# A two-layer decoder step: two of nine modulation chunks computed inside the second and third norm instead of inside the first up-projection

## The chip, the cores and the metric

The kernel runs on one core of one Trainium2 chip. The metric is the time of one execution on the device, in microseconds (us). All arithmetic is fp32. The core has five engines that run their own instruction streams: TensorE (PE in the profile; its weight loads are PEld), VectorE (DVE), ScalarE (ACT), GpSimd (POOL) and SyncE (SP), which here issues the transfers of the weights. They wait for each other through semaphores. TensorE's clock has two levels, 2.4 GHz and 1.2 GHz; the profile shows the granted one as a share, 1.00 or 0.50.

## The reference, cut to what matters

```python
def trunk_layer(l, x, c, ...):                      # two layers; 512 prompt tokens and 8 x 4 sample tokens
    mod = (silu(c) @ ada_w[l] + ada_b[l]).reshape(B, 9, D)
    sh1, sc1, g1, sh2, sc2, g2, sh3, sc3, g3 = mod  # nine chunks of 1024 features
    u = rmsnorm(x, ng[0]) * (1 + sc1) + sh1
    x = x + 0.5 * g1 * swiglu(u, w_ffn_up[l, 0], w_ffn_down[l, 0])
    u = rmsnorm(x, ng[1]) * (1 + sc2) + sh2
    proj = u @ w_in[l]
    ...                                             # conv, rwkv, pooling, attention; gates; merged
    x = x + g2 * (merged @ w_out[l])
    u = rmsnorm(x, ng[2]) * (1 + sc3) + sh3
    x = x + 0.5 * g3 * swiglu(u, w_ffn_up[l, 1], w_ffn_down[l, 1])
```

The condition vector `c` has nine rows (one for the prompt, eight for the samples), so each chunk of `mod` is a product of 9 rows with a 1024 x 1024 matrix: hardly any arithmetic, but 4 MB of weights, four panels of 1 MB. The chunks are numbered 0 to 8 in the order of the line above: chunk 7 is `sc3`, used in the third norm, and chunk 8 is `g3`, used after the second feed-forward part.

## The kernel before, in words

Activations lie as features on the 128 partitions and 544 tokens along the free dimension, handled as two halves of 272. Weights come in panels of 128 x 2048 (1 MB), through a ring of four slots (`ring`, R = 4). SyncE issues all panel loads in the order of `STAGES`, one layer after the other; before it issues panel n it waits until TensorE has used up panel n - 4 (`part_done`). So at most four panels are loaded ahead, in strict order, and a panel's place in that order decides when it can arrive. Two small loads are tied to a place as well: just before place 3 of the first up-projection SyncE issues the masks (layer 0 only, 854 KB) and the rest of the layer's parameters (1066 KB), L583 and L584.

The feed-forward parts multiply in 2 x 2 blocks by a scheme of seven products (Winograd's form of Strassen's): GpSimd makes four sums of each weight panel (L629 to L634), VectorE four sums of the tokens (`tsum`, the lines `y<-u`), and TensorE does seven products of four matmuls for each of the 22 steps q. An fp32 matmul shows as two records in the profile. The first products are taken out of turn: step 0's first product, then step 1's first product (from step 1's panel, `s1`), then the rest of step 0.

Modulation is interleaved. `modulation` multiplies one panel (8 matmuls, `csil` with `ring`) into PSUM bank 6; when four panels are through, ScalarE copies the result (`copy_modulation`), TensorE turns it with two transposes (`turn_modulation`, L715) and VectorE adds the bias (`keep_modulation`). Chunks 0 and 1 stand at the head of a layer. The 28 panels of chunks 2 to 8 stand in the first up-projection (stage `up0`), behind the steps q that the table `ADA_AT` gives them: one, one, two for each chunk, and one a step for the last. `UP_PLACE` gives the place of each step's own panel among the 50 of the stage.

At a norm TensorE adds the squares over the partitions (`sum_squares`, matmuls `ps<-ws,cst`), ScalarE takes logarithm and exponential, VectorE scales `x` into `u`, ScalarE applies the modulation, and TensorE goes on with the first tiles of `u`.

## Time and profile before

| | |
|---|---|
| median of 3 runs | 3264.64 us (3262.07 to 3265.42) |
| the profiled execution | 3265.99 us, of which span 3264.3 us |
| mean granted clock | 0.989 |
| PE busy | 3181.2 us (97%) |
| DVE, POOL, ACT busy | 1156.8, 856.3, 469.7 us |
| DMA | 335.32 MB, 103 GB/s over the span |
| loads of `w_ada` panels | 72 (36 a layer), 1024 KB each |

The span is the time from the first to the last instruction; 1.7 us lie around it. PE's row says that it is nearly always busy, but its time is not all at full clock, and the places where it does wait are few and the same in both layers: the head of a layer, the norms, and the scans in the middle.

### The profile page before, as it was taken

The page shows a single profiled execution, that of the slowest core. Times are in us where ns is not written, and L with a number is a line of the kernel's source. Part 1 is how long each engine was busy: PE and PEld are TensorE (multiplying, and loading weights), DVE is VectorE, ACT ScalarE, POOL GpSimd, SP SyncE. Part 2 cuts the span into 40 slices and gives each one's busy share as a digit, 9 for nine tenths or more (in the row PEclk, how much of TensorE's full clock was granted, in tenths as well). Part 3 has the DMA queues.
Part 4 walks back from the last instruction along what each step waited for, and adds up shares of the span by engine and source line. Part 5 has one row for each costly group of instructions (what it writes and reads, how often), then busy time and mean ns, then how long its engine had stood idle before and what let it go on. Part 6 is the DMA issues. An engine that isn't in the chain of part 4 may idle for free.

```text
span 3264.3 us, 42565 instructions
## 1 busy us (share of the span) xinstructions
PE 3181.2 (97%) x17648; PEld 2514.6 (77%) x17648; DVE 1156.8 (35%) x2169; ACT 469.7 (14%) x844; POOL 856.3 (26%) x741
## 2 busy tenths in 40 slices
PE   7999999999999999999989999999999999999998
PEld 4777887677777778888867778876777777788787
DVE  3222322353232463344232223324433234633432
ACT  2000002413110120000020000034021111200000
POOL 2333330210000234344333333311100003343442
PEclk9999999999999999999999999999999999999999
DMA  6444323431111222222254443233311103222221
GB/s 262 181 161 175 113 81 104 142 120 43 45 50 49 83 77 91 78 79 83 85 220 173 157 174 106 88 111 116 120 49 50 49 33 108 74 81 78 78 81 63
DMA packets 72288, 335.32 MB, mean 103 GB/s; under 512 B 10401, under 2 KB 27553, under 8 KB 38945
## 3 DMA queue, kind: packets, MB, share of 16 engines
q1 hardware_dynamic: 63360, 312.03, 26.4%
q0 software_dynamic: 6176, 16.79, 1.7%
q10 hardware_dynamic: 2560, 3.80, 0.3%
q8 instruction: 140, 2.29, 0.3%
q14 instruction: 52, 0.42, 0.0%
HBM read 326.55 MB, written 6.02 MB: 102 GB/s over the span
## 4 chain that ended last, share of the span: by engine, by line
PE 92%; DVE 3%; ACT 3%; DMA 1%; issue 1%; SPq 0%; DVEq 0%; ACTq 0%
PE ps L660 91%; ACT ws L1378 1%; DVE ws L1648 1%; ACT L1378 1%; DVE proj L1648 1%; DMA lp<-params 0%; DMA ring<-w_up 0%; DVE ws L1651 0%; DMA ring<-w_ada 0%; DVE y L1648 0%; DVE x L1651 0%; ACT proj L1378 0%; DVE masked_room L1994 0%; PE ps L715 0%; ACT u L1378 0%
## 5 line engine op out<-in xcount | busy, mean ns | idle before, releaser
L660 PE MATMUL ps<-u,ring 128*128 128x272 f32 x4608 | 1160.1, 402 | 31.4 <-ACT u L1378 19.7
L660 PEld LDWEIGHTS ps<-u,ring 128*128 128x128 f32 x4608 | 869.8, 193 | 252.5 <-issue 57.3
L1648 DVE TENSOR_TENSOR ws<-ws,ps 128x272 f32<-128x272 f32 (+2 forms) x778 | 346.7, 451 | 1518.6 <-PE ps L660 1509.1
L629 POOL TENSOR_TENSOR masked_room<-ring 128x512 f32<-128x512 f32 (+1 forms) x76 | 96.0, 1263 | 1363.3 <-DVE pause L2320 694.4
L660 PE MATMUL ps<-y,ring 128*128 128x272 f32 x1376 | 352.9, 394 | 2.9 <-DVE proj L1648 2.9
L1378 ACT ACTIVATE ws<-ps 128x272 f32<-128x272 f32 (+1 forms) x398 | 155.1, 396 | 1354.0 <-PE ps L660 1353.7
L660 PE MATMUL ps<-y,masked_room 128*128 128x272 f32 x1296 | 316.0, 393 | 6.7 <-DVE ws L1648 6.7
L660 PE MATMUL ps<-y,ws 128*128 128x272 f32 x1296 | 315.9, 393 | 1.2 <-DVE ws L1648 1.2
L660 PEld LDWEIGHTS ps<-y,ring 128*128 128x128 f32 x1376 | 262.3, 191 | 58.6 <-DVE proj L1648 4.4
L660 PEld LDWEIGHTS ps<-y,masked_room 128*128 128x128 f32 x1296 | 245.4, 190 | 60.3 <-issue 9.9
L660 PEld LDWEIGHTS ps<-y,ws 128*128 128x128 f32 x1296 | 245.7, 190 | 54.2 <-issue 4.0
L629 POOL TENSOR_TENSOR ws<-ring 128x512 f32<-128x512 f32 (+1 forms) x76 | 94.3, 1241 | 620.0 <-PE ps L660 346.2
L1378 ACT ACTIVATE ws<-ws 128x272 f32<-128x272 f32 (+4 forms) x170 | 107.2, 634 | 828.9 <-DVE ws L1648 775.1
L660 PE MATMUL ps<-proj,ring 128*128 128x272 f32 x832 | 200.5, 393 | 1.4 <-DVE proj L1648 1.4
L660 PEld LDWEIGHTS ps<-proj,ring 128*128 128x128 f32 x832 | 157.7, 190 | 35.4 <-DVE proj L1648 2.3
L660 PE MATMUL ps<-ws 64*64 64x64 f32 (+6 forms) x2656 | 173.6, 265 | 2.4 <-DVE ws L2025 2.1
L617 POOL DMA_DIRECT2D ws<-cache x128 | 68.8, 537 | 384.7 <-PE ps L660 324.1
L660 PEld LDWEIGHTS ps<-ws 64*64 64x64 f32 (+5 forms) x2656 | 124.2, 138 | 53.7 <-issue 36.4
L1648 DVE TENSOR_TENSOR proj<-ws 128x272 f32<-128x272 f32 x176 | 162.2, 941 | 6.2
L660 PE MATMUL ps<-u,ws 128*128 128x272 f32 x576 | 142.4, 392 | 0.0
L660 PE MATMUL ps<-u,masked_room 128*128 128x272 f32 x576 | 142.4, 392 | 0.0
L660 PEld LDWEIGHTS ps<-u,ws 128*128 128x128 f32 x576 | 109.4, 190 | 22.6
(195 smaller groups left out, 2613.2 us busy)
## 6 DMA issues: line engine op xcount, KB each, us to landing
ring<-w_up SPq DMA_DIRECT2D x88, 1024.0 KB, 4.8
ring<-w_ada SPq DMA_DIRECT2D x72, 1024.0 KB, 4.9
ring<-w_down SPq DMA_DIRECT2D x32, 1024.0 KB, 4.7
ring<-w_gate SPq DMA_DIRECT2D x32, 1024.0 KB, 4.8
ring<-w_in SPq DMA_DIRECT2D x22, 1024.0 KB, 4.7
ws<-cache SPq DMA_DIRECT2D x128, 128.0 KB, 3.1
ws<-cache POOLq DMA_DIRECT2D x128, 128.0 KB, 3.4
ring<-w_down SPq DMA_DIRECT2D x16, 768.0 KB, 4.1
```

The source lines that it names most:

```text
L617: pool.dma_start(cache[:, n % 4, pg, :], page(l, n, numbers[n % 4][pg]))\
L629: nc.gpsimd.tensor_tensor(sums[:, 0], a21, a22, ALU.add).then_inc(w_sums.sem, 1)
L660: return nc.tensor.matmul(out, lhsT, rhs, start=start, stop=stop, skip_group_check=skip)
L1378: return nc.scalar.activation(out, in_, func, **kw)
L1648: return V.tensor_tensor(out, a, b, op)
```

## The change

The stage `up0` holds five chunks (2 to 6), 20 panels, placed in pairs behind every even step 0, 2, ..., 18. Chunk 7 gets a stage of its own, `ada_in`, between `down0` and `in`; chunk 8 gets `ada_up`, between `out` and `up1`. In both TensorE runs all four panels right behind the sum of squares (`modulated_norm`), in banks that are free there. The turning of chunk 7 stands where that of chunk 8 stood (after three halves of the input projection); that of chunk 8 stands in step 1 of the second up-projection. The halving of `g3` moves with it. The total number of panels, and with it the ring slot in which each later panel lies, is unchanged.

```diff
-ADA_FIRST, ADA_UP = 8, 28
+ADA_FIRST, ADA_UP = 8, 20
...
-    ADA_AT[3 * (_i // CHUNK) + (min(_i % CHUNK, 2) if _i < 6 * CHUNK else _i % CHUNK)].append(_i)
+    ADA_AT[2 * (_i // 2)].append(_i)
...
+def mod_banks(chunk):
+
+    return (2, 5) if chunk == 8 else (6, 7)
...
 STAGES = [("ada", ADA_FIRST, ADA_FIRST), ("up0", FT + ADA_UP, FT + ADA_UP),
-          ("down0", DOWN, DOWN), ("in", 11, 44), ("gate", 24, 2 * FILLS), ("gate_b", 8, 8),
-          ("out", 4, 4), ("up1", FT, FT), ("down1", DOWN, DOWN)]
+          ("down0", DOWN, DOWN), ("ada_in", CHUNK, CHUNK), ("in", 11, 44), ("gate", 24, 2 * FILLS), ("gate_b", 8, 8),
+          ("out", 4, 4), ("ada_up", CHUNK, CHUNK), ("up1", FT, FT), ("down1", DOWN, DOWN)]
...
+            def modulated_norm(l, n, stage, chunk):
+
+                pe_.wait_ge(dn_dve.sem, dn_dve.upto(l, 28 * (n - 1) + 7 * 3 + (2, 3)[n - 1]))
+                sum_squares(l, n)
+                for i in range(CHUNK):
+                    modulation(l, panel(l, stage, i), CHUNK * chunk + i)
+
             def ffn(l, f):
                 if f:
-                    sum_squares(l, 2)
+                    modulated_norm(l, 2, "ada_up", 8)
...
                     if f == 0 and q - 1 in CHUNK_DONE:
                         turn_modulation(l, CHUNK_DONE[q - 1])
+                    if f and q == 1:
+                        turn_modulation(l, 8)
...
+                    elif f and q == 0:
+                        pe_.wait_ge(mod_act.sem, mod_act.upto(l, 9))
+                    elif f:
+                        pe_.wait_ge(mod_done.sem, mod_done.upto(l, 9))
                     product(bz, ws_(0), ts_(0), True)
...
-                sum_squares(l, 1)
+                modulated_norm(l, 1, "ada_in", 7)
...
                 halves_in(0, 3)
-                turn_modulation(l, 8)
+                turn_modulation(l, 7)
                 halves_in(3, 12)
...
                         f(u[:, k, a:b], u[:, k, a:b], ACT.Identity, scale=mod_a[:, 8 * n + k, 0:1],
                           bias=mod[:, 24 * n + k, 0:1]).then_inc(up_done.sem, 1)
+                        if n == 2 and k == 3:
+                            copy_modulation(l, 9 * CHUNK - 1)
+                if n == 1:
+                    copy_modulation(l, 8 * CHUNK - 1)
...
                 if n == 0:
                     modulation_factors(l, 7, (1,), (16,))
+                else:
+                    modulation_factors(l, 9, (), (64,))
...
-                modulation_factors(l, 9, (2,), (64,))
+                modulation_factors(l, 8, (2,), ())
```

Two places in the order of instructions. First SyncE, which issues the loads, from the last six panels of chunks 0 and 1 of layer 0 on. Before:

```order
L593 DMA ring<-w_ada 128x2048 x6
L593 DMA ring<-w_up 128x2048
L593 DMA ring<-w_ada 128x2048
L593 DMA ring<-w_up 128x2048
L583 DMA cst<-constants 128x1708
L584 DMA lp<-params 128x2133
L593 DMA ring<-w_ada 128x2048
L593 DMA ring<-w_up 128x2048
L593 DMA ring<-w_ada 128x2048 x2
```

And after, where the same code lines have other numbers:

```order
L602 DMA ring<-w_ada 128x2048 x6
L602 DMA ring<-w_up 128x2048
L602 DMA ring<-w_ada 128x2048 x2
L592 DMA cst<-constants 128x1708
L593 DMA lp<-params 128x2133
L602 DMA ring<-w_up 128x2048 x2
L602 DMA ring<-w_ada 128x2048 x2
```

Step 1's panel, the second `w_up`, moved from place 2 to place 3 of the stage, and with that from ahead of the two parameter loads to behind them. In layer 1 the order is the same, without the constants.

Second TensorE, at the second norm of layer 0. Before, the last down-projection products, the sum of squares, and the input projection:

```order
L660 MATMUL ps<-proj,ws 128x272 x3
L660 MATMUL ps<-ws,cst 128x272 x6
L660 MATMUL ps<-u,ring 128x272 x24
L715 MATMUL ps<-cst,ws 128x128 x2
L660 MATMUL ps<-u,ring 128x272 x72
```

After:

```order
L669 MATMUL ps<-proj,ws 128x272 x3
L669 MATMUL ps<-ws,cst 128x272 x6
L669 MATMUL ps<-ring,csil 32x256 x32
L669 MATMUL ps<-u,ring 128x272 x24
L724 MATMUL ps<-cst,ws 128x128 x2
L669 MATMUL ps<-u,ring 128x272 x72
```

The 32 modulation matmuls (four panels) stand between the sum of squares and the first tile of `u`. At the third norm it is the same, in front of the second up-projection.

## Rows read from the trace of the kernel before

**Rows 1.** Page: chain, a costly group (busy, mean ns). PE's waits (total, times, longest).
```profile
PE 92%; DVE 3%; ACT 3%; DMA 1%; issue 1%; SPq 0%; DVEq 0%; ACTq 0%
...
L629 POOL TENSOR_TENSOR masked_room<-ring 128x512 f32<-128x512 f32 (+1 forms) x76 | 96.0, 1263 | 1363.3 <-DVE pause L2320 694.4
...
PE ps L660 <- ACT u L1378: 19.7, 5, 4.8
```

**Rows 2.** Timeline of PE in the first up-projection (start us, us, instruction, idle before).
```profile
82.75 2.00 PE L660 MATMUL ps<-u,masked_room 128*128 128x272 f32 x8
84.68 1.93 PE L660 MATMUL ps<-ring,csil 128*32 128x256 f32 x32
86.54 2.10 PE L660 MATMUL ps<-u,ring 128*128 128x272 f32 x8
...
90.31 0.38 PE L715 MATMUL ps<-cst,ws 128*128 128x128 f32 x2
90.53 2.00 PE L660 MATMUL ps<-u,ring 128*128 128x272 f32 x8
...
99.79 1.07 PE L660 MATMUL ps<-ring,csil 128*32 128x256 f32 x16
100.80 0.50 PE L660 MATMUL ps<-u,ring 128*128 128x272 f32 x1
```

**Rows 3.** Timeline of the second norm, layer 0, PE.
```profile
501.31 2.36 PE L660 MATMUL ps<-ws,cst 128*128 128x272 f32 x8 [0.18 <-ACT ws L1378]
...
507.57 12.93 PE L660 MATMUL ps<-u,ring 128*128 128x272 f32 x48 [3.90 <-ACT u L1378]
```

**Rows 4.** Timeline of the third norm, layer 0, PE.
```profile
1200.90 1.18 PE L660 MATMUL ps<-ws,cst 128*128 128x272 f32 x4 [0.21 <-ACT ws L1378]
1206.86 8.06 PE L660 MATMUL ps<-u,ring 128*128 128x272 f32 x24 [4.78 <-ACT u L1378]
1214.76 2.00 PE L660 MATMUL ps<-y,masked_room 128*128 128x272 f32 x8
```

**Rows 5.** Stretches: engines' busy us (records), granted clock, DMA share, GB/s.
```profile
508.70:511.90 3.20, 3.20 (x9) 2.40 (x9) 3.20 (x10) 3.20 (x8) 2.96 (x6) 0.51 0.89 264
...
1205.00:1211.60 6.60, 4.74 (x11) 3.58 (x12) 6.43 (x11) 5.70 (x9) 0.29 (x1) 0.50 0.00 0
...
1662.40:1665.60 3.20, 3.20 (x15) 2.52 (x14) 2.48 (x3) 3.18 (x5) 0.00 (x0) 1.00 0.66 277
```

**Rows 6.** Head of layer 0: PE's timeline; the load issued for place 3.
```profile
41.47 6.95 PE L660 MATMUL ps<-u,ring 128*128 128x272 f32 x16 [1.74 <-DMA ring<-w_up]
...
L593 SPq DMA_DIRECT2D ring<-w_ada x1: 438/438/438, 33.9 to 33.9; - x1
...
DMA to landing us min/median/max: 14.7/14.7/14.7
```

**Rows 7.** Head of layer 1: PE's timeline; the load issued for place 3.
```profile
1659.24 7.23 PE L660 MATMUL ps<-u,ring 128*128 128x272 f32 x24 [2.42 <-ACT u L1378]
1666.31 1.08 PE L660 MATMUL ps<-y,masked_room 128*128 128x272 f32 x4
...
L593 SPq DMA_DIRECT2D ring<-w_ada x1: 328/328/328, 1655.9 to 1655.9; - x1
...
DMA to landing us min/median/max: 10.8/10.8/10.8
```

**Rows 8.** Two panels used, two issued, first one's landing; landing behind six others; page's median.
```profile
1638.72 1.93 PE L660 MATMUL ps<-ring,csil 128*32 128x256 f32 x32 [1.58 <-DVE x L1648]
...
1639.85 1.19 SPq L593 DMA_DIRECT2D ring<-w_ada  x2
...
DMA to landing us min/median/max: 5.8/5.8/5.8
...
DMA to landing us min/median/max: 8.7/8.7/8.7
...
ring<-w_in SPq DMA_DIRECT2D x22, 1024.0 KB, 4.7
```

More of the change, by code:

```diff
@@ L135 @@
 FILLS = 48
-ADA_FIRST, ADA_UP = 8, 28
+ADA_FIRST, ADA_UP = 8, 20
 CHUNK = 4
-assert ADA_FIRST + ADA_UP == 9 * CHUNK
+assert ADA_FIRST + ADA_UP == 7 * CHUNK
 ADA_AT = [[] for _ in range(FT)]
 for _i in range(ADA_UP):
-    ADA_AT[3 * (_i // CHUNK) + (min(_i % CHUNK, 2) if _i < 6 * CHUNK else _i % CHUNK)].append(_i)
+    ADA_AT[2 * (_i // 2)].append(_i)
 UP_PLACE = [q + sum(len(a) for a in ADA_AT[0:q]) for q in range(FT)]
 ADA_PLACE = {i: UP_PLACE[q] + 1 + j for q in range(FT) for j, i in enumerate(ADA_AT[q])}
-CHUNK_DONE = {q: a[-1] // CHUNK + 2 for q, a in enumerate(ADA_AT) if a[-1] % CHUNK == CHUNK - 1}
+CHUNK_DONE = {q: a[-1] // CHUNK + 2 for q, a in enumerate(ADA_AT) if a and a[-1] % CHUNK == CHUNK - 1}
+def mod_banks(chunk):
+    return (2, 5) if chunk == 8 else (6, 7)
 DOWN_CHUNKS = ((0, 4), (4, 4), (8, 3))
@@ L540, in source @@
                     return w_ada[l * 36 + i]
+                if stage in ("ada_in", "ada_up"):
+                    return w_ada[l * 36 + (7 if stage == "ada_in" else 8) * CHUNK + i]
                 if stage == "up0":
@@ L1382, in copy_modulation @@
                 chunk = n // CHUNK
-                stage, k = ("ada", n + 1) if chunk < 2 else ("up0", ADA_PLACE[n - ADA_FIRST] + 1)
+                stage, k = (("ada", n + 1) if chunk < 2 else ("up0", ADA_PLACE[n - ADA_FIRST] + 1) if chunk < 7 else
+                            (("ada_in", "ada_up")[chunk - 7], CHUNK))
                 act.wait_ge(part.sem, part.upto(l, PART0[stage] + k))
                 act.wait_ge(mod_pe.sem, mod_pe.upto(l, chunk))
-                f(turned_mod, ps[:, 6, 0:256], ACT.Copy).then_inc(mod_act.sem, 1)
+                f(turned_mod, ps[:, mod_banks(chunk)[0], 0:256], ACT.Copy).then_inc(mod_act.sem, 1)
             def square(l, n, k, tile):
@@ L1824, in ffn @@
                         keep_modulation(l, CHUNK_DONE[q - 1])
+                    if n and q == 1:
+                        keep_modulation(l, 8)
                     products("M7")
```

18 lines of the change are left out of this document (8 added, 10 removed).

## The prediction, made before the changed kernel had run

> **What bounds the kernel now.** I read the page's chain first, then who TensorE waited for, then the timelines of the places that the change touches. The chain is TensorE's for 92% of the span, and the largest thing that TensorE waits for is ScalarE's writing of `u` at the norms, 19.7 us in 5 waits [rows 1]. So almost every instruction that leaves TensorE's stream shortens the run, unless a wait takes its place, and at the norms there is free time to put instructions into. The reader should see in [rows 3] and [rows 4] how large it is: the sum of squares ends at about 503.5 us and the first tile of `u` starts at 507.57; in the third norm the two points are 1201.9 and 1206.86. These holes also cost clock. After the second norm's hole the clock is at its low level, 9 records in 3.20 us where 15 fit at the high one, and in the third norm it is low from before the first product until about 1211.6 [rows 5].
>
> **Part 1: what leaves the first up-projection.** Eight records of an up-projection product take 1.84 us, 0.23 each. A pair of modulation panels costs 86.54 - 82.75 - 1.84 = 1.95 us of TensorE's time; I use 1.96. A single one costs 100.80 - 99.79 = 1.01, and the 0.09 that stands ahead of the pair as well (84.68 - 82.75 - 1.84): 1.10 us [rows 2]. Before, six chunks have two single places and one pair, and the last has four single ones: 16 x 1.10 + 6 x 1.96 = 29.4 us a layer. After, ten pairs: 19.6. That is 9.7 us a layer (with unrounded costs), 19.4 in all. The turnings, 0.22 us each, are only moved: one goes from the first to the second up-projection. All of this lies on the path, since TensorE has no waits there. It could be less only if the panels of even steps came late. The last panel of a step is freed one whole step ahead (56 records, 12.9 us) and a load takes 4.7 [rows 8], and GpSimd's four sums add 5 (1.26 us each [rows 1]): no wait.
>
> **Part 2: the second norm.** Four panels take 2 x 1.86 = 3.7 us behind the sum of squares, so from 503.6 to 507.3, inside the hole. But the hole's end moves. The four ring slots now hold modulation panels, and the first panel of the input projection, which lay ready, is only asked for when the first of them is used. At the head of layer 1 that issue comes 1.13 us after the modulation's start, and its landing 5.8 us later; the page's median landing is 4.7 [rows 8]. I take 5.2, the middle, since other loads stand right behind it as in the first case: 503.6 + 1.13 + 5.2 = 509.9 us. From there three halves of 16 records at 0.229 us and 0.2 of start come to 521.2; before, they ended at 507.57 + 12.93 less the last record's tail, 520.3, because 15 of the records ran at the low clock [rows 3, 5]. TensorE's longest idle time falls from 3.9 to 2.6 us, and I take it that the clock stays up. Cost +0.8 us a layer, +0.4 by the landing of 4.7, +1.4 by that of 5.8, and 1.7 more if the clock falls after all. The state-cache loads, which SyncE issued in the hole, start some 3 us later behind the panels; the three halves and more lie before their first reader, so nothing.
>
> **Part 3: the third norm.** The panels run from 1202.0 to 1205.8. The second up-projection's first panel lands at 1202.0 + 1.13 + 5.2 = 1208.3 instead of lying ready, the second some 2.5 us behind it, at 1210.8 (277 GB/s at a DMA share of 0.66 [rows 5], so 1 MB at full share takes 2.5 us). Before, 24 records ran from 1206.86, ten of them at half clock, and the fourth product began at 1214.76 with no wait before it [rows 4, 5]. After: product one 1208.4 to 1210.2, product two 1210.9 to 1212.7, product three to 1214.6. ScalarE's extra copy between the fourth and fifth `u` is one short instruction, and product three starts at 1212.7, later than before, so it stays hidden. GpSimd's sums of the first panel, of which three are needed first, now run beside VectorE's token sums instead of before them: 1208.3 + 3 x 1.26 is 1212.1, and 1213.3 if all four are counted. So the fourth product at 1215.0: +0.3 us a layer; from -0.3 (landing at 4.7) to +0.9; with the low clock another 1.0.
>
> **Part 4: the heads of the layers, which nothing in the change's words names.** Step 1's panel moves from place 2 to place 3 of the stage and behind the parameter loads. TensorE needs it for its second product of the up-projection, and no sooner has it done the first than it waits. In layer 0 it waits already now: the product starts at 41.47 as the panel lands. Place 3 is issued at 33.9 and lands 14.7 us later, at 48.5 [rows 6]; what is queued ahead of it is the same number of bytes before and after, so that is the new landing. Everything behind it goes with it: the fourth product needs the 16 records, the token and weight sums are long ready. +7.0 us. The clock is low there before (16 records in 6.95 us) and would be after; if it recovered one stretch earlier, +5.6.
>
> In layer 1 place 3 is issued at 1655.9 and lands at 1666.7 [rows 7]. Before, the last 16 records before 1666.31 ran at full clock (15 records in 3.20 us [rows 5]), 3.7 us, and 0.3 for a copy, so the second product began at 1662.3. After, it begins at 1666.8: +4.5 us. And TensorE is idle for 4.5 us, longer than the 3.9 that the clock fell after in the second norm. If all 16 records then run at half clock that is 0.22 x 16 = 3.6 us more; if none does, nothing. I take the half, 1.8: +6.3 us, between 4.5 and 8.1.
>
> **The sum**, against the profiled execution's own 3265.99 us: -19.4 + 2 x 0.8 + 2 x 0.3 + 7.0 + 6.3 = -3.9, so 3262.1. The median of the runs is 1.35 us lower than the profiled execution; carried over, 3260.7, and I say 3261 us. Of the 19.4 us won, two thirds are given back at the heads of the layers.
>
> On the landing the Trainium skill has a formula (DMA: Bandwidth & Descriptors, "Anatomy of one DMA"): 2.0 us and the bytes at 436 GB/s, so an estimate of 4.4 us for a panel; by it each of the four norms' first panels comes 0.8 us earlier than I took, and the sum would be -7.1. The trace's fastest common landing is 4.7 [rows 8], and I go by that and the 5.8.
>
> **The rivals.**
>
> *The clock falls everywhere.* In the norms a hole of 2.6 us is still there, ahead of a start from a cold queue, and at both heads TensorE stands longer than before. For it: low clock after 3.9 us of idle [rows 3, 5]. Against: 2.6 is a third less, and the modulation keeps TensorE going up to it. Price: 2 x 1.7 + 2 x 1.0 + 1.8 = +7.2 on the sum, +3.3: 3268 us. The Trainium skill states this as a rule that speaks against the change (TensorE: Matmul & The Clock Gate, "HAM oscillation"): a wait for a load ahead of each burst of matmuls lets the clock fall, each time anew. The stretches at 0.51 and 0.50 in the trace agree with it for longer waits.
>
> *The heads cost less.* The clock recovers a stretch earlier in layer 0 (5.6) and does not fall in layer 1 (4.5), and the norms' panels land after 4.7 us: -19.4 + 2 x 0.4 - 2 x 0.3 + 10.1 = -9.1: 3256 us.
>
> *The place of step 1's panel costs nothing.* Then the sum is -19.4 + 2.2 = -17.2, 3247.5 us. For it speaks only that something else might be as late in both heads; against it that the wait for `w_up` ends exactly the idle time before 41.47 [rows 6].
>
> *Slower: the panel behind the norm is the new bound.* At one place of the trace a panel took 8.7 us from issue to landing, with others queued ahead of it [rows 8]. If the three panels asked for 0.9 us apart right behind the first one share the engines with it, rather than follow it, all four norms pay 3.5 us more than I took: +14.0, sum +10.1, 3275 us. It decides for slower from 2.6 us more a norm, that is from a landing of 7.8 us. Against it: 5.8 us in the one case of two panels asked for together.
>
> **How the numbers follow.** Chances: the forecast 45%, the heads cheaper 22%, the clock rival 15%, the late panels 10%, no cost at the heads 8%. A measurement of this kernel can tell about 0.2%, 6.5 us, from no change. Faster by more than that (below 3258): the last, nearly all of the cheaper heads, and a small part of the forecast's own range (3256 to 3266), 32%. Slower by more (above 3271): most of the late panels and a part of the clock rival, with something for what I do not see, 17%. The rest, 51%, is within 0.2%. The range goes from 3252 to 3271 and leaves out the case of no cost at the heads and that of the late panels.
>
> **What would show it.** Right: a wait of TensorE for `w_up` that ends near 48.5 us and another near 1666.7; rows of 64 modulation records behind each sum of squares; first tile of `u` near 510 and, counted from its own sum of squares, 6.4 us into the third norm, both ended by a landing and not by ScalarE; granted clock near 1.00 through the norms; 9.7 us less between the first modulation in the up-projection and its end. Wrong: a steady wait of TensorE for weight sums or panels within the up-projection, landings over 7 us behind the norms, or a start of the second product at 41.5 as before.

## The result and the profile after

The changed kernel takes 3270.74 us (median of 11 runs, 3269.65 to 3271.79), the kernel before 3264.26 in the same series (11 runs, 3261.22 to 3267.06): a ratio of 1.0019, with a 95% interval from 1.0011 to 1.0026. That is 6 us slower. It lies inside the 0.2% that the prediction called no change, but it goes the other way than the forecast of 3261 us; the time is just inside the range. In the profiled executions the span grew from 3264.3 to 3269.0 us, 4.7, where the prediction's sum had -3.9. The numbers below explain these 4.7 us.

The page of the changed kernel, its busy times; and TensorE's waits (us in total, times, longest).

```profile
PE 3177.0 (97%) x17648; PEld 2521.1 (77%) x17648; DVE 1179.9 (36%) x2169; ACT 469.8 (14%) x844; POOL 864.3 (26%) x741
...
PE ps L669 <- DMA ring<-w_up: 19.9, 6, 8.1
...
PE ps L669 <- ACT u L1400: 5.3, 2, 2.7
...
PE ps L669 <- DMA ring<-w_in: 2.5, 1, 2.5
```

The wait for ScalarE's `u` has shrunk from 19.7 us in 5 waits [rows 1] to 5.3 in 2, and the norms' holes now hold modulation panels. In its place stands a wait for `w_up` panels of 19.9 us, where it was 3.5 before. VectorE and GpSimd do the same amount of work as before, yet VectorE is busy for 23 us longer (1156.8 before) and GpSimd for 8 (856.3 before). The prediction had nothing for that. Most of it lies where nobody waits for VectorE, but the few us in the third norms turn out to be one of the causes.

Matching the matmuls of the two traces one by one (modulation left out) and taking the difference of their start times gives this account, in us; a row is what the stretch adds:

| stretch | predicted | layer 0 | layer 1 |
|---|---|---|---|
| head of the layer | +7.0; +6.3 | +6.2 | +6.0 |
| first up-projection | -9.7 a layer | -9.3 | -9.3 |
| second norm with its three halves | +0.8 a layer | +2.1 | +2.3 |
| third norm, up to step 1, with the turning | +0.3 a layer | +3.6 | +3.3 |

The row for the head of layer 1 begins behind step 1 of the third norm: -1.4 up to the first product and +7.4 behind it. The end gives -0.2, and the stretches between the second and the third norm nothing. The heads came as forecast, and the first up-projection nearly. The norms are where the sign turned: 11.3 us in both layers, where 2.2 were predicted. The third norms alone add 6.9 against 0.6, and that is the largest miss.

The head of layer 0, TensorE's timeline (start us, us, instruction, idle before it and what ended it):

```profile
48.51 6.09 PE L669 MATMUL ps<-u,ring 128*128 128x272 f32 x16 [8.06 <-DMA ring<-w_up]
```

The second product starts at 48.51, where it started at 41.47 [rows 6]. This is the landing of place 3 that the prediction read from the trace of before, to 0.1 us. In layer 1 the same wait ends at 1668.07, 1.4 us behind the forecast of 1666.7, which is about what the stream as a whole was late there (1.2), and the 16 records behind it take 6.97 us, almost all at the low clock.

The second norm of layer 0, TensorE's timeline; then a stretch of it (us from and to, length, busy us and records of PE, PEld, DVE, ACT, POOL, granted clock, DMA share, GB/s):

```profile
500.42 3.66 PE L669 MATMUL ps<-ring,csil 128*32 128x256 f32 x64
506.55 12.95 PE L669 MATMUL ps<-u,ring 128*128 128x272 f32 x48 [2.46 <-DMA ring<-w_in]
...
507.00:510.20 3.20, 3.20 (x9) 2.39 (x8) 2.74 (x8) 3.20 (x8) 1.75 (x4) 0.50 1.00 412
```

The order of things is as predicted: modulation, then a wait of 2.46 us for the first panel of the input projection (issued at 501.6, landed 4.9 us later), then `u`. But the 48 records take 12.95 us, as many as they took before [rows 3], because the clock still falls to 0.50. In layer 1 it is the same: the wait is 2.69 us. The profile puts it down to ScalarE, but the panel landed at 2127.17, 5.2 us after its issue, and the first tile started at 2127.21.

The third norm of layer 0: TensorE, then VectorE (with its last three multiplications as a group: ns min/median/max, first and last start; and two rows behind them), then GpSimd, then ScalarE.

```profile
1200.99 3.66 PE L669 MATMUL ps<-ring,csil 128*32 128x256 f32 x64
1206.82 2.10 PE L669 MATMUL ps<-u,ring 128*128 128x272 f32 x8 [2.17 <-DMA ring<-w_up]
1209.32 2.10 PE L669 MATMUL ps<-u,ring 128*128 128x272 f32 x8 [0.39 <-DMA ring<-w_up]
1213.44 3.77 PE L669 MATMUL ps<-u,ring 128*128 128x272 f32 x8 [2.02 <-ACT ws L1400]
1217.07 2.07 PE L669 MATMUL ps<-y,masked_room 128*128 128x272 f32 x8
...
1203.85 8.41 DVE L1673 TENSOR_TENSOR u<-x,ws 128x544 f32<-128x544 f32 x8 [4.72 <-ACT ws L1400]
...
L1673 DVE TENSOR_TENSOR u<-x,ws x3: 1789/1790/1798, 1207.0 to 1210.5; 128x544 f32<-128x544 f32 x3
...
1212.29 1.38 DVE L1673 TENSOR_TENSOR u<-u,mod_a 128x256 f32<-128x256 f32 x1
...
1215.63 1.29 DVE L1673 TENSOR_TENSOR y<-u,y 128x1088 f32<-128x1088 f32 x1
...
1206.90 1.35 POOL L638 TENSOR_TENSOR masked_room<-ring 128x512 f32<-128x512 f32 x1 [28.89 <-DMA ring<-w_up]
1208.21 1.76 POOL L639 TENSOR_TENSOR masked_room<-ring 128x512 f32<-128x512 f32 x1
1209.93 1.75 POOL L641 TENSOR_TENSOR masked_room<-masked_room,ring 128x512 f32<-128x512 f32 x1
...
1207.45 0.36 ACT L1400 ACTIVATE ws<-ps 128x256 f32<-128x256 f32 x1
...
1213.02 0.38 ACT L1400 ACTIVATE ws<-ps 128x272 f32<-128x272 f32 x1
```

VectorE in the third norm of before:

```profile
1204.88 5.44 DVE L1648 TENSOR_TENSOR u<-x,ws 128x544 f32<-128x544 f32 x8 [4.72 <-ACT ws L1378]
...
1212.73 1.29 DVE L1648 TENSOR_TENSOR y<-u,y 128x1088 f32<-128x1088 f32 x1
```

The two panels landed as forecast (4.7 and 6.3 us behind their issue), and products one and two ran almost to plan. The third product is the surprise: it waits 2.02 us for a copy of ScalarE and then runs at half clock, 3.77 us for eight records. The copy is not that of the modulation, 128x256, which was done at 1207.8 and which nobody waited for. It is the copy of the first product's result (128x272, 1213.02), which must be taken before the third product adds to the same bank, and in ScalarE's order it stands behind all eight `u`.

The cause can be read off VectorE: its eight multiplications `u<-x,ws` take 8.41 us, where the same eight took 5.44 before. The first five take 0.72 us each, the last three 1.79, and these three are the ones that run while GpSimd sums the weights of the first panel, from 1206.90 on. Behind them `u<-u,mod_a` takes 1.38 us where it took 0.42. Before, that panel lay ready; its sums began at 1200.24 and were over at 1205.3, as the multiplications began. GpSimd's sums are stretched too, 1.76 and 1.75 us instead of 1.26 [rows 1].

What this costs is set at the fourth product, which needs two token sums. The second of them (`y<-u,y`) ends at 1216.92, and the fourth product starts at 1217.07. Before, the same sum ended at 1214.02, 0.7 us ahead of the product at 1214.76 [rows 4]. So the half clock of the third product is nearly hidden: at full clock it would have been done earlier, and TensorE would have waited for `y` instead.

### The profile page after: what moved, and what is told of

It reads as the page before. It is cut to its first block, busy times and chain, and to the rows that moved or that the text cites. A ratio compares the mean times of both kernels' runs of the same rounds, so it can differ in the third digit from the quotient of the medians.

```text
span 3269.0 us, 42565 instructions
## 1 busy us (share of the span) xinstructions
PE 3177.0 (97%) x17648; PEld 2521.1 (77%) x17648; DVE 1179.9 (36%) x2169; ACT 469.8 (14%) x844; POOL 864.3 (26%) x741
## 4 chain that ended last, share of the span: by engine, by line
PE 91%; DVE 4%; ACT 2%; DMA 2%; issue 1%; SPq 0%; DVEq 0%; ACTq 0%
PE ps L669 90%; DVE ws L1673 1%; ACT ws L1400 1%; DVE proj L1673 1%; DMA ring<-w_up 1%; ACT L1400 1%; DMA lp<-params 0%; DVE ws L1676 0%; DVE u L1673 0%; DMA ring<-w_ada 0%; DVE y L1673 0%; DMA ring<-w_in 0%; ACT proj L1400 0%; DVE masked_room L2023 0%; DVE x L1676 0%
## 5 line engine op out<-in xcount | busy, mean ns | idle before, releaser
L669 PE MATMUL ps<-u,ring 128*128 128x272 f32 x4608 | 1162.6, 402 | 37.8 <-DMA ring<-w_up 19.9
L1400 ACT ACTIVATE ws<-ps 128x272 f32<-128x272 f32 (+2 forms) x398 | 155.1, 396 | 1351.7 <-PE ps L669 1351.6
L1673 DVE TENSOR_TENSOR proj<-ws 128x272 f32<-128x272 f32 x176 | 169.7, 986 | 5.7
```

Source lines behind the costliest of these rows:

```text
L669: return nc.tensor.matmul(out, lhsT, rhs, start=start, stop=stop, skip_group_check=skip)
L1400: return nc.scalar.activation(out, in_, func, **kw)
L1673: return V.tensor_tensor(out, a, b, op)
```

## What was to be decided

Four readings could be held against others.

- *Heads*: the place of step 1's panel alone costs some 12 us; the rival was that the modulation order does it in some other way.
- *Clock*: the second norm pays for a clock that falls even after 2.5 us of idle time; the rival was the interference of the loads.
- *Collision*: GpSimd's sums and VectorE's multiplications hinder each other in the third norm; the rival was that what is won there is taken back, since the same sums then meet VectorE's token sums.
- *Landing*: the first panel, asked for only in the norm, is what the idle time of the norms waits for.

## The experiments

All ratios are against runs of the kernel before on the same chip in the same series; each is the recorded estimate with its 95% interval, and differs a little from the quotient of the two medians. The four series had these medians of before: 3264.65 us (step 1's panel alone, odd pairs, extra matmuls, sums held), 3265.82 (odd pairs with extra matmuls, panel ready, first panel early, second norm only), 3265.42 (early and held, the same with extra matmuls, second norm only with the early panel) and 3265.65 (the last run). Medians of different series that are set side by side below carry that difference of about 1 us. The stretches are again differences of start times against before, in the one profiled execution. The *middle* is the stretch between the three halves of the input projection and the sum of squares of the third norm.

### The heads

Before, with step 1's panel alone moved: the same 28 panels in the first up-projection, but two of them behind step 0.

```diff
-    ADA_AT[3 * (_i // CHUNK) + (min(_i % CHUNK, 2) if _i < 6 * CHUNK else _i % CHUNK)].append(_i)
+    ADA_AT[(0, 0, 1, 2)[_i] if _i < CHUNK else 3 * (_i // CHUNK) + (min(_i % CHUNK, 2) if _i < 6 * CHUNK else _i % CHUNK)].append(_i)
```

> The kernel before with one edit: chunk 2's first two modulation panels stand behind step 0 of the first up-projection (two, one, one instead of one, one, two), so that step 1's weight panel has place 3 as in the changed kernel; the norms are untouched. Theory 'heads': the second product waits for the panel at 48.5 us in layer 0 (+6.2 us) and at about 1667 in layer 1 (+5.9 us with its low clock), so about 12 us slower than before, ratio 1.0037. Rival 'norms': the loss of the change comes from the norms and the later start of step 1 is mostly made up by work that waits for something else anyway: within 3 us of before.

Measured: 3279.08 us, ratio 1.0041 (1.0028 to 1.0055), 14 us slower than before. TensorE's timeline at the head of layer 0:

```profile
47.94 6.52 PE L660 MATMUL ps<-u,ring 128*128 128x272 f32 x16 [8.10 <-DMA ring<-w_up]
```

The same wait of 8.1 us stands in a kernel that has nothing else of the change. The heads add 6.0 and 4.4 us in this execution; the other 1.7 of its 12.1 us of span lie in the middle of layer 1 (+1.8), where a few records ran at the low clock that had run at the high one in before.

The changed kernel, with the pairs behind the odd steps 1, 3, ..., 19. Then step 1's panel stays ahead of the parameter loads.

```diff
-    ADA_AT[2 * (_i // 2)].append(_i)
+    ADA_AT[2 * (_i // 2) + 1].append(_i)
```

> The changed kernel with the pairs behind the odd steps 1, 3, ..., 19 instead of the even ones: step 1's panel has place 1, ahead of the parameter loads. Theory 'heads': the 12.1 us that the heads lost come back, and in layer 0 up to 2 us more than before since the second product no longer waits for a landing at 41.5 but for 39.0; at the end of the up-projection the pair behind step 19 stands nearer to the 1.55 us wait of step 20 or 21. So 12 to 15 us faster than the changed kernel, 6 to 9 faster than before (ratio to before 0.9975). Rival: the head is bound by all the bytes that must arrive and something else is late next, so that less than 6 us come back and it stays slower than or equal to before.

Measured: 3253.14 us, ratio 0.9956 (0.9943 to 0.997), so 17.6 us under the changed kernel. The heads cost -0.1 and, from the first product of layer 1 on, 0.0. Put in alone, the place of the panel costs 14 us in the medians and 10.4 in the stretches; taken out, 12.2 disappear from the stretches. It is the heads' cost. Another 3.6 us came from where the prediction had not looked: the first up-projection gave -11.0 a layer instead of -9.3. The trace of the changed kernel near the end of it, VectorE, GpSimd, TensorE:

```profile
331.49 3.48 DVE L1673 TENSOR_TENSOR ws<-proj,ws 128x816 f32<-128x816 f32 x2
...
331.23 1.46 POOL L641 TENSOR_TENSOR ws<-ws,ring 128x512 f32<-128x512 f32 x1
332.77 1.91 POOL L643 TENSOR_TENSOR ws<-ring,ws 128x512 f32<-128x512 f32 x1
...
335.47 3.90 PE L669 MATMUL ps<-y,masked_room 128*128 128x272 f32 x16 [1.54 <-DVE ws L1673]
```

And the same two instructions with odd pairs, where GpSimd's sums begin only after them:

```profile
321.21 1.35 DVE L1673 TENSOR_TENSOR ws<-proj,ws 128x816 f32<-128x816 f32 x2
...
323.52 1.27 POOL L638 TENSOR_TENSOR ws<-ring 128x512 f32<-128x512 f32 x1 [8.01 <-DMA ring<-w_up]
```

Two sums of VectorE take 3.48 us beside GpSimd and 1.35 without it, and TensorE waits 1.54 us for the result; its start is 1.7 us later for it, in each layer. In before they took 1.35 too, with GpSimd beginning 0.8 us after them. It is the third norm's collision in another place: moving panels by one step moved the moment at which a weight panel is free to be summed.

### The clock in the second norm

The changed kernel, with ten or eight matmul records on constants behind the modulation panels, into banks that are overwritten later. They compute nothing that is used; they only shorten TensorE's idle time.

```diff
                 for i in range(CHUNK):
                     modulation(l, panel(l, stage, i), CHUNK * chunk + i)
+                for i in range((5, 4)[n - 1]):
+                    mm(ps[:, (7, 5)[n - 1], 0:HALF], cmat(ONES), cst[:, 0:HALF])
```

> The changed kernel with matmuls of no use in the holes that are left behind the modulation panels: five (ten records, 2.3 us) at the second norm into bank 7, four (1.8 us) at the third into bank 5, both banks free there. Theory 'clock': TensorE is busy until just before the first panel lands, the clock stays at its high level behind the second norm, 15 records run in 3.4 us instead of 7 or 8, 1.7 us a layer faster; nothing or up to 1.7 a layer at the third, where a second hole remains. So 3 to 5 us faster than the changed kernel. Rival 'latency': the matmuls push the first tile later by their own tail and the second norm's loss is all landing; no gain or 1 us slower.

Measured: 3267.64 us, ratio 1.001 (1.0001 to 1.0019), 3.1 us under the changed kernel. TensorE's timeline of the second norm, and one stretch:

```profile
504.50 2.56 PE L669 MATMUL ps<-cst 128*128 128x272 f32 x10
506.94 11.27 PE L669 MATMUL ps<-u,ring 128*128 128x272 f32 x48
...
508.00:511.00 3.00, 3.00 (x15) 2.49 (x14) 2.32 (x7) 3.00 (x7) 1.28 (x3) 1.00 1.00 411
```

The tiles of `u` start at the same distance from the sum of squares as without the extra matmuls, within 0.2 us, so these delay nothing, and the 48 records take 11.27 us instead of 12.95. In both layers the three halves win 1.7 us. The loads beside them are the same, with a DMA share of 1.00 and 411 GB/s: what cost 1.7 us in each second norm was the clock, and not the loads.

The third norm wins nothing: in both layers its cost is within 0.1 us of that in the changed kernel. TensorE there, a product of layer 0 and then layer 1:

```profile
1210.57 3.59 PE L669 MATMUL ps<-u,ring 128*128 128x272 f32 x8 [2.03 <-ACT ws L1402]
...
2831.76 2.07 PE L669 MATMUL ps<-y,masked_room 128*128 128x272 f32 x8 [1.74 <-DVE y L1675]
```

In layer 0 the third product still waits for ScalarE's copy and still runs at half clock. In layer 1 the first three products now run at full clock, and the fourth waits 1.74 us for VectorE's token sums and starts no earlier than in the changed kernel. So the low clock was not what the third norm paid for.

The profiled execution is 5.6 us shorter than the changed kernel's. The second norms give 3.3 of that, and the heads take 0.9 back. The other 3.2 come from the middle, 1.6 in each layer, where ten records ran slowly in the changed kernel and at full clock here:

```profile
1023.55 4.90 PE L669 MATMUL ps<-u,ring 128*128 128x272 f32 x10
...
1021.74 2.56 PE L669 MATMUL ps<-u,ring 128*128 128x272 f32 x10
```

Whether the extra matmuls cause that gain is not shown. It comes again below in odd pairs with the same matmuls, and does not come in a kernel with fewer of them. The medians of 11 runs differ by 3.1 us, which is what the second norms alone explain.

The same lines with odd pairs:

> Odd pairs and the useless matmuls behind the modulation panels together. If the two causes (place of step 1's panel, clock behind the second norm) are independent, the gains add: 3 to 5 us faster than the odd pairs, about 0.9945 of before. If the clock's gain was chance, no difference to the odd pairs.

Measured: 3245.95 us, ratio 0.9946 (0.9932 to 0.996), 7.2 under odd pairs alone. The second norms are down to +0.4 and +0.6 us. In odd pairs they were +2.2 and +3.7, since in layer 1 of that profile the low clock lasted longer. The third norms stay nearly as they were, +3.6 and +3.1 instead of +3.6 and +3.4. The profiled execution also has about 1.7 us less in the middle of each layer and 4.4 less in the head of layer 0, of which more below, so medians of versions that differ by a few us are not to be read too closely.

### The landing

Odd pairs, with each norm's modulation reading only three panels from memory and its third one twice. The last quarter of chunks 7 and 8 is thus computed with the wrong weights, and 4 MB less are loaded. A ring slot stays free, so that the first panel of the next stage lies ready.

```diff
-          ("down0", DOWN, DOWN), ("ada_in", CHUNK, CHUNK), ("in", 11, 44), ("gate", 24, 2 * FILLS), ("gate_b", 8, 8),
-          ("out", 4, 4), ("ada_up", CHUNK, CHUNK), ("up1", FT, FT), ("down1", DOWN, DOWN)]
+          ("down0", DOWN, DOWN), ("ada_in", 3, CHUNK), ("in", 11, 44), ("gate", 24, 2 * FILLS), ("gate_b", 8, 8),
+          ("out", 4, 4), ("ada_up", 3, CHUNK), ("up1", FT, FT), ("down1", DOWN, DOWN)]
...
-                    modulation(l, panel(l, stage, i), CHUNK * chunk + i)
+                    modulation(l, panel(l, stage, min(i, 2)), CHUNK * chunk + i)
```

> The odd-pairs kernel with three modulation panels loaded per norm instead of four, the third one used twice (so chunks 7 and 8 are computed from wrong weights for their last quarter, and 4 MB less are loaded in all); TensorE's work is the same, but the fourth ring slot holds the next stage's first panel, which lies ready as before the change. Theory 'landing': the first tile of the input projection waits for u only, no low clock behind it: the second norm costs about 0.2 instead of 2.2 us a layer. In the third norm the first product starts as u comes, GpSimd's sums are done early, VectorE is not slowed: 0 to 0.5 instead of 3.0. Together 8 to 10 us faster than the odd pairs. Rival 'work': TensorE's own 3.7 us and the chain through ScalarE and VectorE set the norm's end: less than 3 us faster.

Measured: 3240.07 us, ratio 0.9924 (0.991 to 0.9937), 13 us under odd pairs. TensorE's timeline in the second norm of layer 0:

```profile
487.84 3.66 PE L671 MATMUL ps<-ring,csil 128*32 128x256 f32 x64
491.81 11.50 PE L671 MATMUL ps<-u,ring 128*128 128x272 f32 x48 [0.31 <-ACT u L1402]
```

With the panel there, four modulation panels fit into the hole with 0.31 us to spare, the wait is ScalarE's again and the clock stays up. The second norm then costs -1.5 us in each layer; in layer 0 of odd pairs it was +2.2. This is the price of the ring order: 3.7 us, 2.0 by the landing and 1.7 by the clock that fell behind it. The third norms stand at +1.6 and +2.8 instead of +3.6 and +3.4, with two multiplications still beside GpSimd's sums. The head of layer 0 has 4.6 us less, as in some other profiles. One caveat: this run also loads 4 MB less, so it could win by that alone; the next one, which loads everything, does not share the doubt.

A version that does all the work can have part of it. Odd pairs, with the norm's first modulation panel taken between the steps of the sum of squares, where TensorE waited 0.2 us anyway; its slot is free, and the next load issued, about 2.5 us sooner:

```diff
-            def sum_squares(l, n):
+            def sum_squares(l, n, between=None):
...
+                    if step == 1 and between:
+                        between()
...
-                sum_squares(l, n)
-                for i in range(CHUNK):
+                sum_squares(l, n, lambda: modulation(l, panel(l, stage, 0), CHUNK * chunk))
+                for i in range(1, CHUNK):
```

> Odd pairs, and of the four panels in a norm the first is multiplied ahead of the last two steps of the sum of squares instead of behind them, so that its ring slot comes free about 2 us earlier. Theory 'landing': the next stage's first panel lands 2 us earlier; the sum of squares ends some 0.5 us later; the hole in the second norm shrinks from 2.5 to about 1 us and the clock stays up: 1.5 to 3.5 us a layer there. In the third norm the panel is early too but GpSimd's sums then collide with more of VectorE's tiles: 0 to 1. Together 3 to 7 us faster than the odd pairs. Rival 'work': the delay of the sum of squares is all that shows, 1 us slower.

Measured: 3244.31 us, ratio 0.9936 (0.9922 to 0.9949), 8.8 us under odd pairs. TensorE's timeline, second norm:

```profile
485.10 1.07 PE L669 MATMUL ps<-ring,csil 128*32 128x256 f32 x16
...
488.14 2.80 PE L669 MATMUL ps<-ring,csil 128*32 128x256 f32 x48
492.07 11.50 PE L669 MATMUL ps<-u,ring 128*128 128x272 f32 x48 [1.13 <-ACT u L1402]
```

The wait is for `u` and no longer for a panel, only 1.13 us long, and the 48 records run at full clock. The second norm costs -1.06 us a layer. The third norm gets worse, +4.4 and +4.5: the panel lands sooner and GpSimd's sums now meet four of the eight multiplications.

```profile
1190.41 9.46 DVE L1675 TENSOR_TENSOR u<-x,ws 128x544 f32<-128x544 f32 x8 [5.40 <-ACT ws L1402]
```

### The collision in the third norm

The changed kernel, with GpSimd's first sums in the second up-projection held back until VectorE has written all of `u`:

```diff
-                            pool.wait_ge(x_done.sem, x_done.upto(l, 16))
+                            pool.wait_ge(un_done.sem, un_done.upto(l, U0[2] + 8))
```

> The changed kernel, but GpSimd begins the weight sums of the second up-projection's first panel only when VectorE has written all of u (it waits for the last of the eight normed tiles instead of for x). Theory 'collision': VectorE's last three normed tiles take 0.72 us again instead of 1.79, ScalarE's last u and its copy ahead of product three come 3 us earlier, TensorE's 2.0 us wait there goes and with it the low clock of layer 0; the fourth product comes 1 to 3 us earlier, in each layer: 2 to 6 us faster than the changed kernel. Rival 'late panel': the third norm's loss comes from the landing of its first two panels; then holding the sums makes it slower, by the 2 us that the sums start later, as the fourth product then waits for them.

Measured: 3268.82 us, ratio 1.0009 (1.0 to 1.0018), 1.9 us under the changed kernel. Third norm of layer 0, VectorE and then TensorE:

```profile
1205.83 5.17 DVE L1673 TENSOR_TENSOR u<-x,ws 128x544 f32<-128x544 f32 x8 [4.72 <-ACT ws L1400]
...
1212.98 2.17 DVE L1673 TENSOR_TENSOR y<-u 128x1088 f32<-128x1088 f32 x1
...
1208.84 7.46 PE L669 MATMUL ps<-u,ring 128*128 128x272 f32 x24 [2.21 <-ACT u L1400]
1217.57 2.07 PE L669 MATMUL ps<-y,masked_room 128*128 128x272 f32 x8 [1.28 <-DVE y L1673]
```

The eight multiplications are back at 5.17 us, so their 3 us did come from GpSimd. But only 1.5 us of that reached the end of the third norm in layer 0 and 0.1 in layer 1: the sums now meet the token sums, which take 2.17 us instead of 1.29, and in layer 0 the fourth product waits 1.28 us for them. In layer 1 the panel lands so late that its sums met no multiplication in the changed kernel either, so there was little to win. The collision is real, and the rival is right that holding back only moves it.

The same hold on top of the early first panel, where the collision was largest:

> The first-panel-early kernel, with GpSimd's first weight sums of the second up-projection held until VectorE has written all of u. In the first-panel-early kernel five of VectorE's normed tiles took 1.79 us beside GpSimd and three 0.71 alone, and the third norm cost 4.3 and 5.9 us a layer against that of before. Theory 'collision': all eight take 0.71, u is ready 5 us earlier; the fourth product then waits for three weight sums, 3.8 us from the end of u. 2 to 4 us a layer faster in the third norm: 4 to 8 us faster than the first-panel-early kernel, about 0.992 of before. Rival 'nothing to gain': what the held sums give to u they take back ahead of the fourth product, as in the held kernel before: 0 to 2 us.

Measured: 3248.66 us, ratio 0.9946 (0.9932 to 0.996), against 3244.31 without the hold: no gain, and by the profiles the third norm is 1.4 us slower in each layer. VectorE's row is back at 5.17 us and TensorE's wait has moved:

```profile
1201.82 3.05 PE L669 MATMUL ps<-y,masked_room 128*128 128x272 f32 x8 [2.52 <-DVE y L1675]
```

The fourth product waits 2.52 us for `y`, and another 3.1 us are lost in step 1. The expectation of 4 to 8 us fell, and so did its premise of five slow multiplications, which were four. With two or three extra matmuls in the holes as well:

> The early-and-held kernel with two matmuls of no use behind the panels in the second norm and three in the third, for the holes of 1.1 and 1.7 us left there. Theory 'clock': in the second norm the clock does not fall with a hole of 1.1 us anyway, so nothing there; in the third it was low for 6.8 us behind the hole of 1.7 us, which cost up to 3 us; so 0 to 3 us a layer faster than early-and-held. Rival: at the third norm the clock falls because of the second hole (0.9 us and more) or is hidden by u and the sums, no difference within 1 us.

Measured: 3249.25 us, ratio 0.9949 (0.9936 to 0.9963): no difference, as the rival had it. The clock was not what was left to win there.

### Does the third norm earn anything?

Odd pairs, with only one chunk moved out: chunk 8 goes into the second norm, chunk 7 stays in the first up-projection (its last three pairs behind steps 18, 19 and 20), and the third norm is as before.

```diff
-ADA_FIRST, ADA_UP = 8, 20
+ADA_FIRST, ADA_UP = 8, 24
...
-    ADA_AT[2 * (_i // 2)].append(_i)
+    ADA_AT[2 * (_i // 2) + 1 if _i < 18 else _i // 2 + 9].append(_i)
...
-          ("out", 4, 4), ("ada_up", CHUNK, CHUNK), ("up1", FT, FT), ("down1", DOWN, DOWN)]
+          ("out", 4, 4), ("up1", FT, FT), ("down1", DOWN, DOWN)]
...
-                    modulated_norm(l, 2, "ada_up", 8)
+                    sum_squares(l, 2)
...
-                modulated_norm(l, 1, "ada_in", 7)
+                modulated_norm(l, 1, "ada_in", 8)
```

> Odd pairs, but only the second norm holds panels (those of chunk 8, turned after three halves of the input projection); chunk 7's four stand in the first up-projection behind steps 18 to 20, and the third norm is that of the kernel before. By the traces the third norm costs 3.1 us more with the panels than without, and the two pairs and the turning in the up-projection cost 3.9 us: theory 'third norm earns next to nothing': 0.8 us a layer, 1 to 2 us slower than the odd pairs. Rival: the third norm as changed still pays by all of its 3.9 us, 6 to 8 us slower.

Measured: 3251.88 us, ratio 0.9964 (0.995 to 0.9977); with both norms it was 3253.14. The two cannot be told apart. In the stretches, the third norm costs nothing (0.0 and -0.5) instead of 3.6 and 3.4, and the first up-projection gives -6.6 instead of -11.0. So four panels in the third norm win 4.4 us a layer in the up-projection and cost 3.5 of them again.

With the early first panel in the second norm:

> Panels in the second norm only, the first of them ahead of the last squares; the third norm is that of the kernel before. If the first-panel-early gain (12.6 us in the two profiles less luck at the layer heads, 3.3 a layer in the second norm) comes from the second norm alone, this is 6 to 7 us faster than the second-norm-only kernel, and, as the third norm's panels cost more there than they save (4.3 to 5.9 against 3.9), 0 to 4 us faster than the first-panel-early kernel too. If not, it is slower than that one.

Measured: 3246.53 us, ratio 0.9943 (0.9929 to 0.9957), 5.4 under the one above it; the second norm stands at -1.06. It does not beat the version with both norms, 3244.31.

### Each norm in its own way

The last run puts together odd pairs, the early first panel in the second norm, and in the third norm the order of the changed kernel with eight matmul records on constants behind it.

```diff
-                sum_squares(l, n)
-                for i in range(CHUNK):
+                first = lambda: modulation(l, panel(l, stage, 0), CHUNK * chunk)
+                sum_squares(l, n, first if n == 1 else None)
+                for i in range(2 - n, CHUNK):
                     modulation(l, panel(l, stage, i), CHUNK * chunk + i)
+                for i in range(4 if n == 2 else 0):
+                    mm(ps[:, 5, 0:HALF], cmat(ONES), cst[:, 0:HALF])
```

> Odd pairs; in the second norm the first panel ahead of the last squares (cost there -1.1 us a layer in the profiles, against +2.2 in the odd pairs and +0.35 with the hole filled); in the third norm the panels as in the changed kernel with four matmuls of no use behind them (cost 1.3 to 1.7 us, against 3.3 in the odd pairs, 4.3 to 5.9 with the panel early). If the pieces add: 2.8 us faster than odd-pairs-filled and the fastest correct kernel of this study, ratio 0.993 to 0.9945. If the third norm's cost with the holes filled was luck of the clock there, the same as the first-panel-early kernel or 1 to 2 us slower.

Measured: 3243.57 us (3241.63 to 3245.78), ratio 0.9936 (0.9922 to 0.9949): 22 us under the kernel before and 27 under the changed kernel. Its interval overlaps that of the early first panel in both norms, so which of the two is faster stays open; both beat both kernels. TensorE in the third norm of layer 0, and the fourth product of layer 1:

```profile
1187.28 2.10 PE L669 MATMUL ps<-cst 128*128 128x272 f32 x8
1189.66 2.10 PE L669 MATMUL ps<-u,ring 128*128 128x272 f32 x8 [0.28 <-DMA ring<-w_up]
...
1195.05 2.10 PE L669 MATMUL ps<-u,ring 128*128 128x272 f32 x8 [0.80 <-ACT ws L1405]
1199.63 2.07 PE L669 MATMUL ps<-y,masked_room 128*128 128x272 f32 x8 [2.48 <-DVE y L1678]
...
2806.53 3.76 PE L669 MATMUL ps<-y,masked_room 128*128 128x272 f32 x8 [2.47 <-DVE y L1678]
```

In layer 0 all products run at full clock, eight records in 2.10 us, and the third norm still costs +3.5 us: a wait of 2.48 us for VectorE's token sums, behind the collision, has taken the clock's place. In layer 1 it costs +5.2, as the clock falls in that wait. So the gain expected in the third norm, 1.6 to 2 us a layer, did not come, and the rival of the expectation was right: by the medians this kernel is as fast as the one with the early panel in both norms.

## Why the prediction was wrong, step by step

**Right: the heads.** The step nothing in the change's words named was the largest cost. It was +13.3 by the forecast and +12.2 in the trace, and both runs on it agree. The wait at 48.5 us came to 0.1 us. The small differences are clock: layer 0 ran its 16 records in 6.09 us where 6.95 had been assumed, and layer 1 ran all of its 16 at the low clock where half had been, after it had gained 1.4 us ahead of the first product.

**Part 1, two errors of opposite sign.** The unit costs were too small. I had counted the 0.09 us that stand ahead of a panel, and missed as much behind it. TensorE in before:

```profile
100.80 2.10 PE L660 MATMUL ps<-u,ring 128*128 128x272 f32 x8
102.73 2.00 PE L660 MATMUL ps<-y,masked_room 128*128 128x272 f32 x8
104.57 2.00 PE L660 MATMUL ps<-u,ring 128*128 128x272 f32 x8
```

From 100.80 to 102.73 are 1.93 us, and to 104.57 another 1.84: the eight records behind a panel are 0.09 longer. With 22 places before and 10 after that is 1.1 us more a layer, -10.8, and with the turning that leaves (0.22) -11.0, which is what odd pairs gave. The other error is "no wait". I had worked out that panels and weight sums come in time for TensorE, and they did. I had not asked what VectorE does while GpSimd sums, and there 1.7 us a layer are lost. The two almost cancel, so -9.3 against -9.7 looks like a hit and is not one.

**Part 2, the step that failed: "I take it that the clock stays up".** The landing was taken as 5.2 and was 4.9. But TensorE's idle time of 2.46 us was enough for the low clock, and that is 1.7 us a layer, which the prediction priced as 1.7 and left to the rival. The experiment with the extra matmuls gave 1.7. One reading of before was wrong on the way: the prediction has 15 records at the low clock behind the norm's hole. It was 8, since 48 records of 0.229 us are 11.0 us and they took 12.93; 15 is what fits into 3.20 us at the high clock.

**Part 3, the step that failed: "GpSimd's sums ... now run beside VectorE's token sums instead of before them".** This is the largest miss: +0.3 us a layer by the forecast, +3.6 and +3.3 in the trace. The overlap was taken to cost nothing, and in layer 0 it had the wrong partner besides. The panel lands while VectorE is still multiplying `u`, three of the multiplications take 1.79 us instead of 0.72 and the next instruction 1.38 instead of 0.42. The token sums are 3.9 us later against the sum of squares than before; 0.6 of that was slack, and the fourth product pays 3.3. The copy of the modulation stayed hidden, as predicted. The copy that the third product waits for, that of the first product's result, was not in the prediction.

In layer 1 two delays end at nearly the same time. The landing took 6.0 us, and the clock was low behind TensorE's wait of 3.56. The collision was with the token sums and the two instructions ahead of them, which cost VectorE 3.7 us.

```profile
2828.97 8.62 PE L669 MATMUL ps<-u,ring 128*128 128x272 f32 x24 [3.56 <-DMA ring<-w_up]
```

The second token sum ended at 2837.16 and the fourth product started at 2837.43. The experiments agree that neither can be taken out alone. The hold, which left the clock as it was, won 0.1 us there. The extra matmuls, which brought the clock back, won nothing, since the fourth product then waited 1.74 us for `y`. In layer 0 the hold won 1.5 and the extra matmuls nothing: there it is the collision.

**The rivals.** The clock rival named the right stretch: it had 3.3 on the sum where 4.7 came. Its parts fit less well. It had 1.0 for the clock in each third norm, where bringing the clock back won nothing, and knew nothing of the collision. The late panels did not occur, with landings of 4.7 to 6.3 us. These are also above the 4.4 us that the prediction worked out from the Trainium skill; the fit in that section (DMA: Bandwidth & Descriptors, "Anatomy of one DMA") is one for transfers that GpSimd issues, and these were issued by SyncE. The rule of the Trainium skill that was set against the change (TensorE: Matmul & The Clock Gate, "HAM oscillation") is borne out here at shorter waits than I had granted it: 0.50 after 2.46 us of waiting for a load, and 1.00 with that wait filled. Other waits as short did not always do it: in the last run the clock stayed up behind one of 2.48 us.

I set the chances with the clock at 15%, on the argument that 2.6 us is a third less than 3.9. That argument had no row behind it. An idle time between one that kept the clock and one that lost it is undecided, and both prices belong in the sum.

## What to carry to other kernels

When work moves into an idle gap, ask first what lay ready for the end of that gap, since an ordered ring of loads pushes the next panel back by as many places as were put ahead of it. Then look at which other engines the new arrival sets going, and what runs on VectorE at that moment: here a weight panel that came later held up VectorE's work so far that each third norm gave back 3.5 of the 4.4 us that its panels had saved. Before putting a low clock right, look at what the next product waits for: in the third norm the clock's loss was covered by VectorE's, and filling the hole won nothing. A table that places loads should be tried with its positions shifted by one, because the cheapest gain of this study, 17.6 us, was that.

## What the runs showed of the hardware

**VectorE and GpSimd side by side.** A VectorE multiplication of 128x544 with both inputs in the on-chip memory SBUF takes 0.72 us alone and 1.79 beside GpSimd's sums; a token sum of 128x1088 1.29 and 2.17; a pair of 128x816 sums 1.35 and 3.48. GpSimd's 128x512 sums go from 1.26 to 1.76. VectorE's `ws<-ws,ps` of 128x272, with one input in PSUM, takes 0.44 us both ways at the median, 218 times beside GpSimd's sums and 510 times alone in the changed kernel. The Trainium skill says as much (SBUF — State Buffer, "Who interferes with whom"): a VectorE instruction with two SBUF inputs contends with a GpSimd instruction that reads SBUF, for a lock held over the whole instruction. That agrees with the trace: the instructions named here that grew have both inputs in SBUF, the one that did not grow has one in PSUM, and what a multiplication grew by, 1.07 us, is close to one GpSimd sum of 1.26. The rule had been at hand for the prediction and was not applied.

**The clock.** It fell to the lower of its two levels, 0.50, after TensorE had stood idle for 2.46 us (second norm, layer 0) and 2.69 (layer 1), and stayed at 1.00 after 1.13 us and after 0.31. The length of the idle time alone does not decide: in the last run eight records behind a wait of 2.48 us took 2.07 us (third norm, layer 0), and the same eight behind 2.47 us took 3.76 (layer 1). In layer 0's head the low stretch was 10.2 us long in some profiles (before, odd pairs) and 3.4 in others (odd pairs with filled holes, or with the early panel), although the instructions there stand in the same order; that is worth some 4 us. The middle of a layer varies too, from -1.7 to +1.8 us against before. I found no reason for that in the traces, and it belongs to the spread between medians of versions that differ by less than that.
